# First stage of a decoder trunk: four x transfers, heads 0 and 1 interleaved, GpSimd's part on VectorE and ScalarE

**Profile.** The page is one execution under the profiler, slowest core; times in us unless marked ns, Lnnn a source line. Parts: engine busy times, 40 slices in busy tenths (PEclk is TensorE's granted clock), DMA queues, the critical chain, the costliest instruction groups (busy, mean ns, idle before and its releaser), DMA issues.

```text
span 370.8 us, 6667 instructions; the slowest of 8 cores (365.8 to 370.8 us)
## 1 busy us (share of the span) xinstructions
PE 322.8 (87%) x2879; PEld 166.0 (45%) x2879; DVE 161.7 (44%) x377; ACT 101.5 (27%) x196; POOL 57.7 (16%) x79
## 2 busy tenths in 40 slices
PE   0599998999999958888799999999999999986664
PEld 0278887724364425444374554334755333321111
DVE  0695999994267234668854632102330100100002
ACT  2652541338023304019041124232321211200001
POOL 0565261050000068850000000000000000000000
PEclk9999999999999978888999999999999999999999
DMA  6998973089996998545589889999999999999992
GB/s 146 302 338 245 317 265 119 0 275 301 321 380 219 293 350 294 227 151 195 194 283 337 306 273 310 338 348 339 339 345 346 353 338 310 346 338 338 350 384 90
DMA packets 16302, 105.19 MB, mean 284 GB/s; under 512 B 1936, under 2 KB 2448, under 8 KB 4240
## 3 DMA queue, kind: packets, MB, share of 16 engines
q1 hardware_dynamic: 14976, 101.39, 81.4%
q10 hardware_dynamic: 1296, 3.36, 2.8%
HBM read 104.48 MB, written 0.26 MB: 282 GB/s over the span
## 4 chain that ended last, share of the span: by engine, by line
PE 63%; DMA 20%; DVE 10%; issue 5%; ACT 2%; SPq 0%; DVEq 0%; ACTq 0%
PE ps L355 24%; DMA late_ring<-wall 8%; DMA buf<-wall 8%; PE ps L471 5%; DVE buf L1187 3%; PE ps L348 3%; DMA buf<-x_t 3%; PE ps L474 3%; PE ps L644 2%; PE ps L405 2%; PE ps L498 2%; PE ps L633 2%; PE ps L787 2%; PE ps L401 2%; PE ps L761 2%
## 5 line engine op out<-in xcount | busy, mean ns | idle before, releaser
L355 PE MATMUL ps<-ring,h_last 128*64 128x512 f32 x136 | 40.6, 685 | 2.6 <-issue 2.6
L398 PE MATMUL ps<-x_hi,w_hi 128*128 128x512 f32 x64 | 27.5, 429 | 12.0 <-ACT x_hi L902 12.0
L401 PE MATMUL ps<-x_lo,w_hi 128*128 128x512 f32 x64 | 27.7, 433 | 1.5 <-DVE x_lo L1161 1.4
L1187 DVE SCALAR_TENSOR_TENSOR buf<-buf,cols 128x509 f32<-128x509 f32 (+2 forms) x24 | 26.2, 1092 | 0.9
L1478 DVE TENSOR_TENSOR resid<-resid,ps 128x256 f32<-128x256 f32 x6 | 2.3, 418 | 55.7 <-PE ps L355 55.7
L869 POOL TENSOR_TENSOR w_lo<-ring,w_hi 128x1024 fp32r<-128x1024 f32 x8 | 20.1, 2512 | 30.6 <-ACT w_hi L902 30.6
L355 PE MATMUL ps<-ring,lhs 128*64 128x512 f32 x104 | 24.1, 597 | 0.4 <-DVE lhs L1485 0.4
L892 POOL TENSOR_TENSOR tap_tmp<-a_feat,cols 128x128 f32<-128x128 f32 x31 | 12.7, 409 | 54.0 <-ACT a_feat L902 51.7
L398 PEld LDWEIGHTS ps<-x_hi,w_hi 128*128 128x128 f32 x64 | 13.1, 205 | 14.9 <-issue 12.6
L644 PE MATMUL ps<-lhs,buf 32*32 32x16 f32 (+2 forms) x608 | 9.7, 186 | 10.0 <-issue 10.0
L355 PEld LDWEIGHTS ps<-ring,h_last 128*64 128x64 f32 x136 | 10.4, 150 | 16.3 <-issue 15.7
(11 more groups left out here) (305 smaller groups left out, 514.1 us busy)
## 6 DMA issues: line engine op xcount, KB each, us to landing
ring<-wall SPq DMA_DIRECT2D x57, 1024.0 KB, 14.9
buf<-wall SPq DMA_DIRECT2D x19, 1024.0 KB, 20.8
late_ring<-wall SPq DMA_DIRECT2D x9, 1024.0 KB, 24.9
rows<-wall SPq DMA_DIRECT2D x4, 1024.0 KB, 26.2
mem_buf<-wall SPq DMA_DIRECT2D x3, 1024.0 KB, 6.5
buf<-x_t SPq DMA_DIRECT2D x3, 512.0 KB, 11.7
rows<-rows_d ACTq DMA_DIRECT2D x1, 1088.0 KB, 13.7
mem_buf<-mem_d ACTq DMA_DIRECT2D x1, 1024.0 KB, 12.1
```

The source lines that it names most:

```text
L355: ins = t.matmul(ps[e * 64:e * 64 + 64, bank, :], left, w[:, e * HALF:(e + 1) * HALF], start=first, stop=last)
L398: t.matmul(ps[:, bank, :], hi[:, at], x_hi[:, k, :], start=k == 0, stop=False)
L401: t.matmul(ps[:, bank, :], hi[:, at], x_lo[:, k, :], start=False, stop=False)
L1187: ins = v.scalar_tensor_tensor(out=dst[:, sh:T], in0=src[:, 0:T - sh], scalar=w(j), in1=dst[:, sh:T], op0=ALU.mult, op1=ALU.add)
```

**Timings so far.**

| | before |
|---|---|
| time, median of 3 runs | 373.7 us |
| span of the profiled execution, slowest core | 370.8 us (cores 365.8 to 370.8) |
| busy: PE / DVE / ACT / POOL | 322.8 / 161.7 / 101.5 / 57.7 us |
| first conv product (L471) | 73.14 us |
| a_tok (L1245) formed at | 87.60 us |
| chain that ended last: PE / DMA / DVE | 63% / 20% / 10% |

**Computes.**

```python
h = rmsnorm(x, norm_mix)                       # x (512, 1024)
z = h @ w_in
a_in, dq, dk, dv, dgate, dbeta, da, gm_in, pool_in, gate_in = split(z)
q, k, v = split(silu(causal_dwconv(concatenate([dq, dk, dv]), dn_conv_w)))   # 4 taps
beta = sigmoid(dbeta)
g = -exp(dn_a_log) * softplus(da + dn_dt_bias)
gam = cumsum(g)                                # within chunks
a = glu(a_in)                                  # 31-tap conv, layer norm, silu follow
o = gated_delta_rule(q, k, v, g, beta)
```

**Patch.** x comes in four transfers of two slices each, not five, and the weights of heads 0 and 1 are asked for right after the first of them, in two whole slabs. Heads 0 and 1 run side by side, two slices at a time as x arrives. GpSimd's share of the stage goes: w_lo is formed by VectorE, all squares by ScalarE in two instructions of 2,048 elements. The factor norm_mix on h_last is applied by ScalarE (eight copies) and VectorE multiplies once by rstd. The sum of squares stands behind head 2, the broadcast of rstd between the two halves of head 3, the beta and decay product behind head 3. The diff, cut:

```diff
-X_PARTS = [(0, 1), (1, 2), (2, 4), (4, 6), (6, 8)]
+X_PARTS = [(0, 2), (2, 4), (4, 6), (6, 8)]
@@ sync
-            sp.dma_start(ring[:, 0, 0:HALF], wall[0][:, 0:HALF]).then_inc(part_in, 16)
             for n, (first, after) in enumerate(X_PARTS):
                 sp.dma_start(xin[:, first:after, :], x_t[:, first:after, :]).then_inc(x_in[n], 16)
-                if n == 1:
-                    sp.dma_start(ring[:, 0, HALF:D], wall[0][:, HALF:D]).then_inc(raw_in[0], 16)
-            sp.dma_start(ring[:, 0, D:2 * D], wall[0][:, D:2 * D]).then_inc(raw_second, 16)
+                if n == 0:
+                    sp.dma_start(ring[:, 0, 0:D], wall[0][:, 0:D]).then_inc(part_in, 16)
+                    sp.dma_start(ring[:, 0, D:2 * D], wall[0][:, D:2 * D]).then_inc(raw_in[0], 16)
@@ tensor
-            kv_head(0)
-            kv_head(1)
+            for part in range(0, KT, 2):
+                for n in range(2):
+                    if part == 0:
+                        pe.wait_ge(s["w_hi"], n + 1)
+                    high(n, (part, part + 1))
+            low(0)
+            low(1)
+            kv_head(2)
             pe.wait_ge(s["sq_sum"], 1)
             ...   # ms: 8 columns
+            kv_high(3)
+            ...   # rstd broadcast (was behind the beta/decay product)
+            low(3)
             ...   # beta/decay product
-            ...   # rstd broadcast
-            kv_head(2)
+            kv_head(4)
             pe.wait_ge(s["bd_rows"], 1)
             t.transpose(ps[:, 5, 0:P], bd_rows[:, :], ident).then_inc(s["small_mm"], 1)
-            kv_head(3)
-            kv_head(4)
+            kv_head(5)
+            kv_head(6)
             ...   # gam
-            kv_head(5)
+            kv_head(7)
             ...   # rows of gam
-            kv_head(6)
-            kv_head(7)
@@ gpsimd
-            low(0)
-            for k in range(1, KT, 2):
-                g.tensor_tensor(x_sq[:, k, :], xin[:, k, :], xin[:, k, :], ALU.mult).then_inc(s["x_squared"], 1)
-            for n in range(1, 8):
-                low(n)
@@ scalar
+            x_high(0)
+            x_high(1)
+            act.dma_start(rows[:, 0:8], rows_d[0:8].partition_broadcast(P)).then_inc(s["rows_in"], 16)
+            high(0)
             high(1)
-            for k in range(0, KT, 2):
-                a.activation(x_sq[:, k, :], xin[:, k, :], ACT.Square).then_inc(s["x_squared"], 1)
+            for k in range(2, KT):
+                x_high(k)
+            high(2)
+            for n in range(2):
+                a.activation(x_sq[:, 4 * n:4 * n + 4, :], xin[:, 4 * n:4 * n + 4, :], ACT.Square).then_inc(s["x_squared"], 1)
             ...   # late rows, resid, norm_f asked for here, as before
-            high(2)
+            high(3)
+            high(4)
             ...   # square root for rstd
-            high(3)
-            high(4)
+            high(5)
+            for k in range(KT):
+                copy(h_last[:, k, :], xin[:, k, T - P:T], "h_gain", col("norm_mix", k))
+            high(6)
+            high(7)
@@ vector
+            def low(n):
+                dve.wait_ge(s["w_hi"], n + 1)
+                v.tensor_tensor(w_lo[:, n % SPLITS, :], ring[:, n // 2, n % 2 * D:n % 2 * D + D],
+                                w_hi[:, n % SPLITS, :].bitcast(F32), ALU.subtract).then_inc(s["w_lo"], 1)
+            x_low(0); x_low(1); low(0); low(1); x_low(2) ... x_low(7)
             ...   # wbd
+            low(2)
-            done(v.tensor_tensor(x_sq[:, 1:4:2, :], x_sq[:, 1:4:2, :], x_sq[:, 5:8:2, :], ALU.add))
-            done(v.tensor_tensor(x_sq[:, 0:4:2, :], x_sq[:, 0:4:2, :], x_sq[:, 4:8:2, :], ALU.add))
+            done(v.tensor_tensor(x_sq[:, 0:4, :], x_sq[:, 0:4, :], x_sq[:, 4:8, :], ALU.add))
             ...   # two more sums, then
+            low(3)
+            low(4)
             ...   # 1/sqrt, copy of rstd, then take and short_conv of the heads, with
+            low(5)   # behind head 1's convolution
+            low(6)   # behind head 2's
+            low(7)   # behind head 3's
-            done(v.tensor_tensor(h_last[:, :, :], xin[:, :, T - P:T], rstd..., ALU.mult))
-            v.tensor_tensor(h_last[:, :, :], h_last[:, :, :], gain..., ALU.mult).then_inc(s["h_ready"], 1)
+            dve.wait_ge(s["h_gain"], KT)
+            v.tensor_tensor(h_last[:, :, :], h_last[:, :, :], rstd..., ALU.mult).then_inc(s["h_ready"], 1)
```

More of the change, by code:

```diff
@@ L92 @@
 NTH = {}
-for _names in ("ms_mm bd_mm rstd_mm bd_t gam_mm", "pool_sum_mm pool_w_mm mix_mm qsum_mm attn_mm",
+for _names in ("ms_mm rstd_mm bd_mm bd_t gam_mm", "pool_sum_mm pool_w_mm mix_mm qsum_mm attn_mm",
                "a_t q_t c_t a_back a_norm_t o_t"):
@@ L277, in trunk @@
         part_in = sem("part_in")
-        raw_second = sem("raw_second")
         x_in = [sem(f"x_in{n}") for n in range(len(X_PARTS))]
@@ L284, in trunk @@
                  "res_root r_ready h_lhs pair_act pair_dve pair_tr pair_t_act pair_t_dve ln_var ln_root "
-                 "cols_in const_in rows_in late_in mem_in out_sent x_squared sq_sum ms_root ms_ready h_ready kv_taken "
+                 "cols_in const_in rows_in late_in mem_in out_sent x_squared sq_sum ms_root ms_ready h_gain h_ready kv_taken "
                  "k_conv v_conv k_silu k_sq v_silu bd_rows bd_exp bd_act g_ready gam_ready rows_mm dec_pre "
@@ L383, in gate, with high @@
                 product(name, GATE_BANK[b], own, kts=kts)
-            def kv_head(n):
-                bank = n % HEADS
+            def high(n, ks):
+                for k in ks:
+                    w = w_hi[:, n % SPLITS, k * P:(k + 1) * P]
+                    if n < 2:
+                        pe.wait_ge(s["x_hi"], k + 1)
+                    t.matmul(ps[:, n % HEADS, :], w, x_hi[:, k, :], start=k == 0, stop=False)
+                    if n < 2:
+                        pe.wait_ge(s["x_lo"], k + 1)
+                    t.matmul(ps[:, n % HEADS, :], w, x_lo[:, k, :], start=False, stop=False)
@@ L388, in kv_head, with kv_high @@
+            def low(n):
+                pe.wait_ge(s["w_lo"], n + 1)
+                for k in range(KT):
+                    ins = t.matmul(ps[:, n % HEADS, :], w_lo[:, n % SPLITS, k * P:(k + 1) * P], x_hi[:, k, :], start=False,
+                                   stop=k == KT - 1)
+                ins.then_inc(unit_done if n % 2 else s["kv_even"], 1)
+            def kv_high(n):
                 if n >= HEADS:
                     pe.wait_ge(s["kv_taken"], n - HEADS + 1)
-                hi, lo = w_hi[:, n % SPLITS, :], w_lo[:, n % SPLITS, :]
@@ L392, in high @@
[L392 to L420, removed]
@@ L421, in kv_head @@
-                ins.then_inc(unit_done if n % 2 else s["kv_even"], 1)
-            kv_head(0)
-            kv_head(1)
+                pe.wait_ge(s["w_hi"], n + 1)
+                high(n, range(KT))
+            def kv_head(n):
+                kv_high(n)
+                low(n)
+            for part in range(0, KT, 2):
+                for n in range(2):
+                    if part == 0:
+                        pe.wait_ge(s["w_hi"], n + 1)
+                    high(n, (part, part + 1))
+            low(0)
@@ L429, in _ @@
             ins.then_inc(s["small_mm"], 1)
+            kv_high(3)
+            pe.wait_ge(s["const_in"], 16)
+            pe.wait_ge(s["ms_ready"], 1)
+            for c in range(NC):
+                ins = t.matmul(ps[:, 6, c * P:(c + 1) * P], tok_rstd[:, c:c + 1].to_broadcast([P, P]), ident, start=True,
+                               stop=True)
+            ins.then_inc(s["small_mm"], 1)
+            low(3)
             pe.wait_ge(s["wbd_ready"], 1)
@@ L865, in _ @@
             g = nc.gpsimd
[L866 to L870, removed]
-            low(0)
-            for k in range(1, KT, 2):
-                pool.wait_ge(x_in[X_PART[k]], 16)
-                g.tensor_tensor(x_sq[:, k, :], xin[:, k, :], xin[:, k, :], ALU.mult).then_inc(s["x_squared"], 1)
-            for n in range(1, 8):
-                low(n)
             pool.wait_ge(s["dec_exp"], 2)
@@ L904, in _ @@
             act.dma_start(cols[:, :], cols_d).then_inc(s["cols_in"], 16)
-            act.dma_start(rows[:, 0:8], rows_d[0:8].partition_broadcast(P)).then_inc(s["rows_in"], 16)
             def high(n):
@@ L911, in high, with x_high @@
                     act.wait_ge(*((unit_done, (m + 1) // 2) if m % 2 else (s["kv_even"], m // 2 + 1)))
[L912 to L915, removed]
+                act.wait_ge(*((raw_in[n // 2], 16) if n else (part_in, 16)))
                 copy(w_hi[:, n % SPLITS, :], ring[:, n // 2, n % 2 * D:n % 2 * D + D], "w_hi")
[L918 to L924, removed]
+            def x_high(k):
                 act.wait_ge(x_in[X_PART[k]], 16)
                 copy(x_hi[:, k, :], xin[:, k, :], "x_hi", col("norm_mix", k))
-            high(1)
-            for k in range(0, KT, 2):
-                a.activation(x_sq[:, k, :], xin[:, k, :], ACT.Square).then_inc(s["x_squared"], 1)
+            act.wait_ge(s["cols_in"], 16)
```

(56 more changed lines are left out.)

**Forecast.** VectorE bounds the kernel where the change acts, through a_tok: its run shortens to about 45.5 us but starts later, ending 1 to 2.6 us later, softened to plus 1.2 us. Forecast 374.9 us, range 370.8 to 378.3.

**Effect.** The edit cost 0.63% of the run time.

The kernel after the change took 375.89 us (median of 20 runs, 373.3 to 378.73) beside 373.62 us for the kernel before (20 runs). The ratio is 1.0063, with a 95% interval of 1.0043 to 1.0083: slower by 1.6 to 3.1 us.

A forecast was written before the change was run, and what follows sets the result against it.

The forecast's parts named there:

- no real change: Whole kernel: time within 1% of the kernel before, chance 0.56, against 0.21 faster and 0.23 slower.
- small loss of 1.2 us: Whole kernel: VectorE's later end carried through TensorE, softened by the earlier weight stream, adds 1.2 us.
- What bounds the stage: a_tok: First stage: TensorE's pool and gate product waits for a_tok, formed at 87.6 after the last convolution at 83.9 and silu.
- VectorE's run from rstd to the last convolution: First stage, VectorE: about 5.5 us and a 1.22 us pass leave, three low passes add 3.7; 48.6 becomes about 45.5.
- rstd comes at 39.4 to 41: First stage: rstd, behind head 2 and head 3's high half, comes at 41, or 39.4 with weights two microseconds sooner.
- VectorE ends 1 to 2.6 us later than before: First stage, VectorE: convolutions end at 84.9 to 86.5, though conv itself may start 2 us sooner.
- The chain from the copy of head 2's weights to rstd: First stage: copy at 25.6, squares and sums to 35, column products 36, head 3's high half 39.7, rstd 41.
- the two microseconds that the prediction allowed at best: First stage: weights may land two microseconds sooner because late rows are asked for later, giving rstd at 39.4.
- After that TensorE is packed, so the shift should carry.: Behind the convolutions: TensorE has no slack, so VectorE's 1 to 2.6 us delay passes on, softened to plus 1.2 us.
- an earlier start of the weight stream: Weight transfers: their earlier start gives back part of VectorE's delay, leaving plus 1.2 us; no separate size given.
- Slower by over 1% if rstd comes very late: First stage: late x transfers put rstd at 43 to 44, last convolution near 89, time 378.5 us; slower chance 0.23.
- faster only if rstd comes at 36: First stage: a faster kernel needs rstd at 36 or a shift only later stages give; faster chance 0.21.

**Why the prediction came out right, and where its sum did not.**

The prediction was 374.9 us with a range of 370.8 to 378.3; the kernel took 375.89, 0.63% more than before (0.43 to 0.83%). The forecast of no real change, with a small loss of 1.2 us, was right, and so was its ground: what ends the first stage is not TensorE but a_tok, the operand of the product pool_vg, which VectorE and ScalarE form behind all the short convolutions. The size came from other terms than the prediction gave.

The main cause: the change brought TensorE to its wait for a_tok 4 to 5 us earlier and a_tok only 0.3 us earlier. TensorE therefore idled 4.2 to 5.3 us there (0.5 to 0.9 before), the clock granted to it fell to 0.50 (1.2 GHz), and the product behind the wait took 17.9 us instead of 15.9. Starting 0.3 us earlier, it ended 1.7 us later. Over the kernels timed, the time went with the end of this product: 0.989 of the kernel before with the end at 99.7 us, 1.002 at 102.4, 1.014 at 106.6. In the two profiled executions themselves only 0.5 us of the 1.7 is left at the end (368.7 and 369.1 us, mean spans of the cores); the one after the change was the fastest of its 20.

- *What bounds the stage: a_tok, by VectorE's last convolution and by ScalarE's silu, DMA issues and table load.* Right, and shown: with the last two silu moved behind the sigmoids, and nothing else altered, a_tok came 2.7 us earlier and the kernel took 0.989 of the one before, where it had taken 1.006. The same move in the kernel before the change, with a_tok 0.9 us earlier, gave 0.997.
- *VectorE's run from rstd to the last convolution falls from 48.6 to about 45.5 us.* Right: 45.1. The two heads' convolutions that GpSimd had stretched to 4.34 us took 2.32. The trace agrees with the Trainium skill here: GPSIMD Engine Reference, section 8 (Key points), says that GpSimd shares its SBUF interfaces with VectorE and contends with VectorE's instructions that have two SBUF inputs. A third convolution, 6.47 us beside the one multiply of 4.8 us that GpSimd keeps, was left as it was.
- *rstd comes at 39.4 to 41, and VectorE ends 1 to 2.6 us later than before.* The direction of the first part was right, the size wrong. rstd came 3.3 us later (36.5 against 33.2, means of the cores), where the prediction had 4.1 to 5.7 (from 35.28), and the run was 3.5 us shorter, where it had 3.1, so that VectorE ended 0.2 us earlier. The chain from the copy of head 2's weights to rstd was summed well: 15.4 us, and 15.7 measured. Its start was not: the prediction took 25.6 us from the slowest core, where this copy lay 2.9 us behind the mean of the cores and rstd only 2.0. On the mean the copy moved from 22.7 to 20.8 us, which is the two microseconds that the prediction allowed at best (with them its own sum gives 39.0, not 39.4).
- *"After that TensorE is packed, so the shift should carry."* This is the step that failed. TensorE was packed, but not at the same pace: the idle wait cost it the clock, 2.0 us that the sum had no term for. The total came near by luck: this missing 2.0 us stood in for the 1 to 2.6 us by which VectorE was wrongly thought to end late. With four extra matmuls in the wait the granted clock was 1.00 again and the product took 16.1 us; the kernel then took 1.002 of the one before (0.999 to 1.006), and without them, timed again in the same manner, 1.004 (1.001 to 1.007). That the idle wait slows the product is shown by it; that this alone is the lost time is only likely, since the two intervals overlap. What an earlier start of the weight stream gives, by which the prediction softened its sum, no run tells.
- On what an idle wait does to the clock, the Trainium skill, in TensorE: Matmul & The Clock Gate, Part 1 (The HAM clock gate), says that the clock is halved while TensorE has been idle, and that activity releases it. The trace agrees, with 0.50 behind the wait of 4.2 us and 1.00 behind one of 0.66.
- *Slower by over 1% if rstd comes very late; faster only if rstd comes at 36.* Neither came about. On the core that the prediction worked from, rstd at 36 is 0.7 us later than before, and measured were 3.3 us on the mean of the cores. A condition on rstd alone is too little, though: with only the broadcast of rstd brought forward, rstd came 1.5 us earlier than after the change and the kernel was slower (1.014), since VectorE then waited 3.1 to 4.9 us for the beta/decay product behind head 3, and a_tok came 2.5 us later. VectorE's run hangs on where TensorE puts all the small products, not one.

The change is not a bad one: with the silu moved in both kernels it gains about 0.8% (0.989 against 0.997). Its gain stood behind a wait on another engine. With the beta/decay product and the broadcast of rstd both put ahead of head 3, rstd came 1.0 us earlier, VectorE waited 0.8 us for the transposed rows of beta and decay behind two heads, and a_tok came no earlier (85.3 us). The kernel took 0.999 (0.995 to 1.003); whether that is less than the 1.004 of the kernel after the change stays open.

**What to carry to other kernels.**

When a stage is made faster on one engine, look up what ends the wait at its end, on every engine that feeds it, down to the order of the instructions there; here two silu that nobody waited for yet stood ahead of two sigmoids that TensorE waited for. A wait that grows on TensorE is not free even if the work behind it starts on time: price the matmuls behind it at the lower clock. And compare moments on the mean of the cores, since the profiled core of one run can be some microseconds ahead of or behind that of another.

**What the runs showed of the hardware.**

After an idle wait of 4.2 us the granted clock was 0.50 for the next 3.7 us of dense work and 0.67 in the 2.9 us after that. Shorter waits went either way. Behind the wait of 2.06 us, with the silu moved, the product took 15.9 us on five cores, as before the change at the full clock, and 17.4 on the other three. On core 2 after the change a wait of 1.29 us ahead of the column products of the sum of squares was followed by a granted clock of 0.50 between 32 and 34 us, and waits of 0.5 to 0.9 us ahead of the product, before the change, by none below 1.00 on any core.

On the profiled core the granted clock was also 0.89 between 240 and 300 us after the change, where it was 1.00 before. The other cores of its die had 0.89 to 0.94 there, cores 4 and 5 0.95, cores 6 and 7 1.00. The chain of waits shows that the weights hid most of it: before, it ran through 30.9 us of DMA into one tile from 298.4 on, and TensorE did its work under them; after, TensorE itself is the chain until 331, and the last weights land 0.7 us later than before. Both chains near the end, before the change (start, length, what):

```profile
298.38 30.89 DMA buf<-wall
329.31 0.94 PE ps L355 x3
330.25 31.47 DMA late_ring<-wall
361.76 3.68 PE ps L355 x16
```

and after it:

```profile
322.23 7.66 PE ps L353 x32
329.89 0.68 PE ps L346 x4
330.57 0.46 PE ps L353
331.03 31.39 DMA late_ring<-wall
362.42 0.04 issue
362.46 3.68 PE ps L353 x16
```

Why that clock was lower so late in the kernel no run here tells, but the change alone does not bring it. When the unaltered kernel was timed and profiled again, cores 2 to 7 had 1.00 from 240 to 330 us (cores 0 and 1 had 0.81 to 0.82), and with the wait filled all eight had 1.00; the kernel after the change was slower in that repeat too, by 0.4%.
